# An encoder block on eight cores: where the Fourier gate's projection stands in the mixer stage, and which SBUF places the weight stream uses there

## The edit

The chunks and units of the Fourier gate (`gf0`, `gf1`) move from behind v to directly behind q, both in the stream and on TensorE. v's eight features are then computed in four groups of two, with the transposes of h between them. `positions(0)` and `positions(1)` move into the first and second softmax round, the two `fourier` stand together in the third, and `ga0` is split around the third round's scores. ScalarE and VectorE follow with their copies. kq, q_hi, p_turned, the transposed h and mem get other addresses; the place of k's chunk (24 KiB) is left out of the ring behind k, and those at 48 and 56 KiB in place of two others. Two places that lie in the first feed-forward's activations (`F + 8`, `F + 16`) take loads as soon as these are dead (`chunk_used` at `FIRST["k"]`), where before only the one at `hi_kib[0]` was added there, one chunk use later.

```diff
 _wide("q")
+_wide("gf")
 _chunks("v", (D_TILES, COLS))
-_wide("gf")
...
-TURNED_PLACES = 3, 4
+KQ_PLACE = 1
+TURNED_PLACES = 6, 7
...
-        if c not in JOINED.values() and not (c >= FIRST["k"] and b in TURNED_PLACES):
+        if c not in JOINED.values() and not (c >= FIRST["k"] and b in (KQ_PLACE, *TURNED_PLACES)):
...
-SLOT, BEFORE = places(RING, {FIRST["k"] - 1: 1, FIRST["q0"] + 1: 1, FIRST["q1"] + 1: 1, FIRST["f1"]: 1, FIRST["yf0"]: 3, FIRST["ya0"] + 1: 3,
-                             FIRST["ck0"]: 1, FIRST["out"] + 1: 1, FIRST["ffn2_0"] + 1: 1, FIRST["ffn2_2"] + 1: 1, FIRST["ffn2_8"] + 1: 1})
+SLOT, BEFORE = places(RING, {FIRST["k"] - 1: 1, FIRST["q0"] + 1: 1, FIRST["q1"] + 1: 1, FIRST["f1"]: 2, FIRST["ya0"] + 1: 5,
+                             FIRST["out"] + 2: 3, FIRST["ffn2_0"] + 1: 1, FIRST["ffn2_2"] + 1: 1, FIRST["ffn2_8"] + 1: 1})
+assert SLOT[FIRST["k"]] == KQ_PLACE
...
-        kq = at("kq", [P, 3, TOKENS], F)
-        head_a = at("head_a", [P, 3, TOKENS], F + 6)
+        kq = at("kq", [P, 3, TOKENS], 24)
+        head_a = at("head_a", [P, 3, TOKENS], 64)
...
-        h_turned = at("h_turned", [P, D_TILES, TOKEN_TILES, P], F + 32)
+        h_turned = at("h_turned", [P, D_TILES, TOKEN_TILES, P], 48)
...
-        p_turned = at("p_turned", [P, TOKEN_TILES, 2, 2, OWN], F + 16)
+        p_turned = at("p_turned", [P, TOKEN_TILES, 2, 2, OWN], F)
...
-        mem = at("mem", [P, D_TILES, MEM_LEN], F + 40)
+        mem = at("mem", [P, D_TILES, MEM_LEN], 8)
...
-        raw_kib = [16, 24, 32, F + 32, F + 40, 40, 48, 56, F + 24, hi_kib[2], hi_kib[3], hi_kib[0], X, X + 8,
-                   X + 16, F + 8, hi_kib[1], F, 8, F + 32, 0, F + 16, F + 40]
+        raw_kib = [16, 24, 32, F + 32, F + 40, 40, 48, 56, F + 24, hi_kib[2], hi_kib[3], F + 8, F + 16, X, hi_kib[0],
+                   X + 8, X + 16, hi_kib[1], 24, 48, 56, 0, F, 8]
...
-            ("chunk_used", HI_LAST[3] + 1), ("chunk_used", FIRST["k"] + 1), ("v_features", 1), ("v_features", 2),
-            ("v_features", 3), ("roped", 2), V_USED, ("k_lo", 2), ("h_turned", D_TILES), ("zt_full", 2),
+            ("chunk_used", HI_LAST[3] + 1), ("chunk_used", FIRST["k"]), ("chunk_used", FIRST["k"]), ("v_features", 1),
+            ("roped", 2), ("v_features", 2), ("v_features", 3), V_USED, ("k_lo", 2), ("zt_full", 1), ("zt_full", 2),
             ("scores", N_HEADS // 2), ("pv", N_KV), ("chunk_used", FIRST["cv"] + 1))))
 
...
-        MEM_WITH = SLOT.index(raw_kib.index(F + 32, RING))
+        MEM_WITH = SLOT.index(raw_kib.index(24, RING))
...
                 if c == MEM_WITH:
+                    sp.wait_ge(S["h_turned"], D_TILES)
                     sp.dma_start(mem[:, :, :], memT).then_inc(S["mem_loaded"], 16)
...
+            unit_out(U["gf0"])
             head_squares(1)
             head_root(1)
+            unit_out(U["gf1"])
             turned_high(0)
+            q_high(q_source, q_hi, (S["roped"], 2), S["q_hi"])
             turned_high(1)
-            q_high(q_source, q_hi, (S["roped"], 2), S["q_hi"])
             turned_high(2)
             turned_high(3)
-            v_out(0)
-            turned_high(4)
             act.wait_ge(S["h_turned"], 4)
             k_high(kq[:, 0:2, :], k_both, (S["roped"], 1), S["k_hi"])
-            for tt_ in range(1, TOKEN_TILES):
+            turned_high(4)
+            for tt_ in range(TOKEN_TILES):
                 v_out(tt_)
             turned_high(6)
...
             scale_probs(3)
-            unit_out(U["gf0"])
             o_rows(0)
             turned_even(2)
-            unit_out(U["gf1"])
             exponentials(4)
             exponentials(5)
             scale_probs(4)
             scale_probs(5)
+            z_rows_out()
             o_rows(1)
             turned_even(4)
-            z_rows_out()
             exponentials(6)
             exponentials(7)
             scale_probs(6)
             scale_probs(7)
+            unit_out(U["ga0"])
             o_rows(2)
-            unit_out(U["ga0"])
             z_turned_out()
...
             q_low_part(q_of, q_lo, q_hi, S["q_hi"], S["q_lo"])
+            k_low(kq[:, 0:2, :], k_both, S["k_hi"], S["k_lo"])
             turned_low(5)
             dve.wait_ge(S["own_turned"], 1)
             nc.vector.tensor_copy(h_tokens[:, :, :], own_turn_bank.rearrange("p (n c) -> p n c", c=COLS))\
                 .then_inc(S["h_tokens"], 1)
-            k_low(kq[:, 0:2, :], k_both, S["k_hi"], S["k_lo"])
...
-            zt_out(0)
             turned_low(7)
             row_maxima(0)
             row_maxima(1)
             row_inverse(0)
             row_inverse(1)
-            zt_out(1)
+            zt_out(0)
             turned_odd(1)
             row_maxima(2)
             row_maxima(3)
             row_inverse(2)
             row_inverse(3)
+            zt_out(1)
             turned_odd(3)
...
             combine(U["q0"])
+            unit(U["gf0"])
+            combine(U["q1"])
+            piece(U["gf1"], 0)
+            head_stat(1)
+            piece(U["gf1"], 1)
             pe.wait_ge(S["k_out"], 1)
             pe.wait_ge(*lo_ready(FIRST["v"]))
             pe.wait_ge(S["head_neg_half"], 1)
             for k in range(0, 2):
                 v_feature(k)
-            combine(U["q1"])
+            pe.wait_ge(S["taken"], 2)
+            turn_features(0)
+            pe.wait_ge(S["unit_out"], 4)
+            turn_features(1)
             for k in range(2, 4):
                 v_feature(k)
-            head_stat(1)
-            pe.wait_ge(S["taken"], 2)
-            turn_features(0)
-            pe.wait_ge(S["unit_out"], 2)
-            turn_features(1)
-            for k in range(4, D_TILES):
-                v_feature(k)
-            pe.wait_ge(S["taken"], 2)
             turn_features(2)
             turn_features(3)
-            turn_own()
+            for k in range(4, 6):
+                v_feature(k)
             turn_features(4)
             turn_features(5)
+            for k in range(6, D_TILES):
+                v_feature(k)
+            turn_own()
+            turn_features(6)
+            turn_features(7)
...
-                if g == 0:
-                    pe.wait_ge(S["zt_out"], 2)
...
-            positions(0)
-            turn_features(6)
-            turn_features(7)
-            piece(U["gf0"], 0)
             scores(0)
             scores(1)
-            positions(1)
+            positions(0)
             turn_probs(0)
             turn_probs(1)
             scores(2)
             scores(3)
-            piece(U["gf0"], 1)
             values(0)
-            unit(U["gf1"])
+            positions(1)
             turn_probs(2)
             turn_probs(3)
-            fourier(0)
             scores(4)
             scores(5)
+            fourier(0)
             fourier(1)
             values(1)
+            piece(U["ga0"], 0)
             turn_probs(4)
             turn_probs(5)
-            piece(U["ga0"], 0)
             turn_positions()
             scores(6)
             scores(7)
+            piece(U["ga0"], 1)
             values(2)
-            piece(U["ga0"], 1)
             piece(U["ga1"], 0)
             turn_probs(6)
             turn_probs(7)
```

More of the change, by code:

```diff
@@ L226, in encoder_block @@
         ff = at("ff", [P, max(PART_TILES), 2, TOKENS], F, F32R)
-        kq = at("kq", [P, 3, TOKENS], F)
-        head_a = at("head_a", [P, 3, TOKENS], F + 6)
+        kq = at("kq", [P, 3, TOKENS], 24)
+        head_a = at("head_a", [P, 3, TOKENS], 64)
         head_b = at("head_b", [P, 3, TOKENS], T)
         head_c = at("head_c", [P, 3, TOKENS], T + 6)
-        partner = at("partner", [P, 2, TOKENS], F + 12)
-        rope_cos = at("rope_cos", [P, TOKENS], F + 20)
-        rope_sin = at("rope_sin", [P, TOKENS], F + 22)
+        partner = at("partner", [P, 2, TOKENS], F)
+        rope_cos = at("rope_cos", [P, TOKENS], F + 4)
+        rope_sin = at("rope_sin", [P, TOKENS], F + 6)
         v_rows = at("v_rows", [P, TOKEN_TILES, N_KV, HEAD_DIM], X + 26)
-        h_turned = at("h_turned", [P, D_TILES, TOKEN_TILES, P], F + 32)
+        h_turned = at("h_turned", [P, D_TILES, TOKEN_TILES, P], 48)
         z_t = [at("z_t0", [P, 4, 2 * OWN], 98), at("z_t1", [P, 4, 2 * OWN], SM + 7)]
         k_both = at("k_both", [P, 2, 2, TOKENS], 0, F32R)
-        q_hi = at("q_hi", [P, D_TILES, 2, OWN], F + 20, F32R)
+        q_hi = at("q_hi", [P, D_TILES, 2, OWN], F + 4, F32R)
         q_lo = at("q_lo", [P, D_TILES, 2, OWN], T, F32R)
@@ L1772, in weight_stream @@
     fourier = column_chunks(a["w_fourier_branch"][0], BANK)
-    chunks += [*column_chunks(k), *blocks(q), *v, *blocks(gate_f), f0, f1, *ga, *fourier,
+    chunks += [*column_chunks(k), *blocks(q), *blocks(gate_f), *v, f0, f1, *ga, *fourier,
                *blocks(a["w_attn_branch"][0]), ck0, *(out[b] for b in (0, 2, 1, 3)), ck1, *column_chunks(a["w_cq"][0]),
```

## The program it belongs to

```python
h = x + 0.5 * swiglu(rmsnorm(x, g_ffn1), w1_gate, w1_up, w1_down)
n = rmsnorm(h, g_mix)
q, k, v, f, gate_f, gate_a = split(n @ w_in)
y_f = fourier_mixer(f) @ w_fourier_branch        # real part of a 2-D FFT: positions x 128 channels
y_a = gqa_axial_attention(q, k, v, q_gain, k_gain, tables) @ w_attn_branch   # 16 q heads, 4 kv heads
h = h + (sigmoid(gate_f) * y_f + sigmoid(gate_a) * y_a) @ w_out
h = h + memory_cross_attention(rmsnorm(h, g_cross), rmsnorm(mem, g_mem), w_cq, w_ck, w_cv, w_co)
h = h + 0.5 * swiglu(rmsnorm(h, g_ffn2), w2_gate, w2_up, w2_down)
out = rmsnorm(h, g_final)
```

## Where the time went without the edit

| what | value |
|---|---|
| time, median of 3 runs | 561.08 us (560.85 to 561.86) |
| the profiled execution's own time | 560.27 us |
| its span, slowest core | 558.2 us (all cores 557.3 to 558.2) |
| granted TensorE clock, mean | 0.998 to 0.999 |
| TensorE busy | 550.9 us, 99% |
| VectorE / ScalarE / GpSimd busy | 232.9 / 172.7 / 18.4 us |
| weight loads busy on TensorE's load side | 434.7 us |
| DMA moved | 105.79 MB, mean 190 GB/s |
| share of PE in the chain that ended last | 97% |

### One profiled run, no edit

The page is one execution under the profiler, slowest core; times in us unless marked ns, Lnnn a source line. Parts: engine busy times, 40 slices in busy tenths (PEclk is TensorE's granted clock), DMA queues, the critical chain, the costliest instruction groups (busy, mean ns, idle before and its releaser), DMA issues.

```text
span 558.2 us, 7144 instructions; the slowest of 8 cores (557.3 to 558.2 us)
## 1 busy us (share of the span) xinstructions
PE 550.9 (99%) x3099; PEld 434.7 (78%) x3099; DVE 232.9 (42%) x271; ACT 172.7 (31%) x216; POOL 18.4 (3%) x29
## 2 busy tenths in 40 slices
PE   9999999999999999999999999999999999999996
PEld 7888888888888888888888888886986667866664
DVE  3857443532442543442235427568852222221111
ACT  3745322411122232321024014443573530231120
POOL 0000000000000000000000000010000900000000
PEclk9999999999999999999999999999999999999999
DMA  8969322422432242233244734357999999999994
GB/s 236 331 220 260 117 76 81 143 79 76 114 112 75 81 141 81 75 112 96 58 114 141 203 107 150 112 153 200 331 323 318 345 341 343 343 336 324 335 345 151
DMA packets 16878, 105.79 MB, mean 190 GB/s; under 512 B 2128, under 2 KB 2768, under 8 KB 5328
## 3 DMA queue, kind: packets, MB, share of 16 engines
q1 hardware_dynamic: 16128, 104.41, 58.4%
q10 hardware_dynamic: 720, 0.94, 0.5%
HBM read 105.08 MB, written 0.26 MB: 189 GB/s over the span
## 4 chain that ended last, share of the span: by engine, by line
PE 97%; DMA 1%; ACT 1%; DVE 0%; issue 0%; SPq 0%; DVEq 0%; ACTq 0%
PE ps_b L1390 18%; PE ps_a L397 7%; PE ps_a L399 7%; PE ps_a L398 7%; PE ps_b L397 7%; PE ps_b L399 7%; PE ps_b L398 6%; PE ps_d L399 4%; PE ps_c L399 4%; PE ps_c L397 4%; PE ps_c L398 4%; PE ps_d L397 4%; PE ps_d L398 4%; PE ps_a L1528 1%; PE ps_a L1643 1%; PE ps_a L1539 1%
## 5 line engine op out<-in xcount | busy, mean ns | idle before, releaser
L541 ACT ACTIVATE w_hi<-raw 128x2048 fp32r<-128x2048 f32 (+1 forms) x33 | 61.1, 1857 | 73.8 <-PE ps_c L399 35.8
L865 DVE TENSOR_TENSOR w_lo<-raw,w_hi 128x2048 fp32r<-128x2048 f32 (+1 forms) x33 | 73.2, 2218 | 1.5 <-ACT w_hi L541 1.3
L397 PE MATMUL ps_a<-x_parts,w_hi 128*128 128x512 f32 x160 | 62.6, 392 | 0.0
L399 PE MATMUL ps_a<-x_parts,w_lo 128*128 128x512 f32 x160 | 62.3, 389 | 0.0
L398 PE MATMUL ps_a<-x_parts,w_hi 128*128 128x512 f32 x160 | 62.3, 389 | 0.0
L397 PE MATMUL ps_b<-x_parts,w_hi 128*128 128x512 f32 x144 | 56.0, 389 | 0.0
L398 PE MATMUL ps_b<-x_parts,w_hi 128*128 128x512 f32 x144 | 56.0, 389 | 0.0
L399 PE MATMUL ps_b<-x_parts,w_lo 128*128 128x512 f32 x144 | 56.0, 389 | 0.0
L1390 PE MATMUL ps_b<-raw,scaled 128*64 128x256 f32 (+1 forms) x448 | 48.7, 373 | 0.0
L1390 PEld LDWEIGHTS ps_b<-raw,scaled 128*64 128x64 f32 x448 | 32.0, 137 | 14.0 <-issue 1.2
L865 DVE TENSOR_TENSOR up_t<-ps_b,row_factor 128x1024 f32<-128x1024 f32 x10 | 12.2, 1223 | 67.2 <-PE ps_b L399 67.2
(11 more groups left out here) (257 smaller groups left out, 825.6 us busy)
## 6 DMA issues: line engine op xcount, KB each, us to landing
raw<-stream SPq DMA_DIRECT2D x89, 1024.0 KB, 11.8
raw<-stream SPq DMA_DIRECT2D x4, 768.0 KB, 5.4
first_raw<-stream SPq DMA_DIRECT2D x3, 768.0 KB, 13.1
h<-xT SPq DMA_DIRECT2D x3, 512.0 KB, 13.5
mem<-memT SPq DMA_DIRECT2D x1, 1024.0 KB, 14.4
raw<-stream SPq DMA_DIRECT2D x2, 512.0 KB, 32.2
h<-xT SPq DMA_DIRECT2D x2, 256.0 KB, 4.6
first_raw<-stream SPq DMA_DIRECT2D x1, 384.0 KB, 6.9
```

Source lines behind the costliest of these rows:

```text
L397: nc.tensor.matmul(out, a[0], b[0], start=start, stop=False)
L399: return nc.tensor.matmul(out, a[1], b[0], start=False, stop=stop)
L541: return nc.scalar.activation(out, in_, ACT.Copy, scale=scale)
L865: return nc.vector.tensor_tensor(out, a, b, op)
```

## Expected

TensorE was taken to bound the kernel. 561.08 + 0.3 (wait) + 0.2 (seams) - 0 (loads) = 561.6 us at worst; vanishing waits take back 0.2 to 0.4, so 561.3 us, 8 in 10 between 560.4 and 562.3.

## On the chip

Run time stayed within half a per cent, up by 0.15%.

The changed kernel took 562.25 us (median of 20 executions), the kernel before, beside it, 561.35 us (20 executions). The ratio is 1.0015, 95% interval 1.0008 to 1.0022: slower by 0.84 us, between 0.45 and 1.2 us. The forecast was 561.3 us and within 0.2%. The time lies in the stated range (560.4 to 562.3 us), at its upper edge, and the change of 0.15% lies inside the bound, though its interval reaches just past it. The slowdown is real and larger than my sum.

The account below looks back on a forecast made before the run.

Parts of the forecast that it names:

- What bounds the kernel: Whole kernel: TensorE, busy 550.9 of 558.2 us; no less computed, so only gaps and small seam costs can change.
- The loads: DMA hole at 376 to 380 us: filled, stream up to 4 us earlier, off the path, 0 us gained.
- One new wait in the third softmax round, 0.3 us: Third round's scores directly behind the transposes, waiting for ScalarE's copy of the turned probabilities: a second gap, 0.3 us added.
- Seams, 0.1 to 0.3 us, with 0.2 us in the sum: Lone pieces: one pair joined (gf0), two split (gf1, and ga0 from ga1), costing 0.1 to 0.3 us more.
- Small waits that vanish may take back 0.2 to 0.4 us.: Other small waits, no place named: their vanishing may take back 0.2 to 0.4 us from 561.6 us.
- the strongest way to a slower time: First scores behind v: copies of v, k, h queue up, TensorE waits 1 to 2 us, 562.6 us; slower chance 0.18.

## Looking back

### Why the prediction was right, and where its sum was wrong

The forecast was 561.3 us (560.4 to 562.3) and a change within 0.2%. The kernel took 562.25 us, 0.05 us inside the range, and the change was 0.15%. What bounds the kernel and what the loads do was foreseen; three of the terms that make the time were too small or missing, and an allowance that stood on nothing made the sum smaller still. That the time still fell inside was in part luck.

The main cause of the slower time is TensorE's new order in the mixer stage, not the loads. That stage, from the first matmul of q to the first of the Fourier branch's unit, went from 70.63 to 72.26 us on every core. With three details of the order undone (a Fourier product back between the turned probabilities and the scores of the third round, the two pieces of gf1 joined, ScalarE's copy of the second h tile ahead of q's parts), and the gate still ahead of v and the loads still early, it took 71.21 us, and the time fell to 561.23 us, a timed ratio of 1.0002 to the kernel before (0.9992 to 1.0012).

- **What bounds the kernel.** The forecast took TensorE's order as the bound: no work is removed, so only gaps and seams can change. That was right. From the Fourier branch to the last norm all cores took 102.67 us in both kernels.
- **The loads.** They were said to fill the idle stretch of the DMA engines at 376 to 380 us and to gain nothing. They filled it (264 GB/s in place of 0), the stream ended 2 to 3 us sooner, and with the two loads made late again the time was 562.22 against 562.25 us. Right.
- **One new wait in the third softmax round, 0.3 us.** It came. With one Fourier product put back between the turned probabilities and the scores, the stage was 0.40 us shorter. The term counted the gap only (TensorE's wait table has 0.3 us for one such wait before the change) and left out what comes behind it: after the wait the first scores matmul takes 0.50 us where it takes 0.23 us in a row. The two Fourier products in a row gave back about 0.2 us of that.
- **Seams, 0.1 to 0.3 us, with 0.2 us in the sum.** This step was mis-sized, and its rule was wrong. I took any lone piece for a seam, from 1.88 us for a lone piece and 3.45 us for two in a row; but that pair stood behind `values`, and behind a 128-column group a pair takes 3.60 us. The trace shows that what costs is a change between matmuls of 128 and of 64 columns: a piece takes 1.88 us behind a 128-column group and 1.73 us behind `values`, which has 64 columns too; a turn of q takes 0.37 us behind a piece and 0.22 us behind v. So ga0 (split around `scores(6)` and `scores(7)`, which are the fourth round's) and ga1, with `values` between them, cost nothing for being split (their four pieces took 7.21 us before and 7.22 after). gf1, split by the heads' statistic, cost 0.37 us: undoing all three details gave 1.05 us, and undoing the Fourier order and ScalarE's order alone gave 0.40 and 0.28. With gf1 joined and nothing else undone the stage stayed at 72.26 us, since the later statistic then delayed ScalarE's copy of the second h tile.
- **Left out: the turn of the fourth h tile.** It waited for ScalarE's copy of the second, which had been put behind 2.6 us of q's copies. With that copy ahead of them again the stage was 0.28 us shorter. The forecast did name copies that queue up in a fixed order as the strongest way to a slower time, but looked for them at the first scores and at 1 to 2 us.
- **"Small waits that vanish may take back 0.2 to 0.4 us."** This failed. By the chain only the turn of z got clearly shorter, by 0.15 us, against 1.8 us of growth elsewhere. The allowance stood on no row. Without it the sum gave 561.6 us; with the three terms as measured (0.40, 0.28, 0.37) it gives 562.1 us.

TensorEngine Tiling (Array Packing) of the Trainium skill, under Key Properties, says that changing the tiling mode drains TensorE. This trace agrees: about 0.15 us on the way into the 64-column shape (1.88 against 1.73 us for a piece) and 0.15 to 0.2 us on the way out (0.37 against 0.22 us for a turn of q, 1.06 against 0.86 us for the statistic).

Two things stay open. With the three details undone the stage is still 0.58 us longer than before. By the chain this is spread over the turn of q1 and the heads' statistic, which now stand behind 64-column pieces (0.15 and 0.19 us), the second position transform behind `values` (0.2 us), and the first Fourier product (3.61 in place of 3.44 us), which now follows that transform closely; VectorE's copy of the transform ended only 0.06 us before it. The turn of z gives 0.14 us back. No run took these apart, and none put the old SBUF addresses back; away from the seams the groups take the same time in both kernels (two features of v 2.87 us, a position transform behind the scores 3.57 us).

And the timed ratio gives 0.84 us (0.45 to 1.2) for a stage that is 1.63 us longer in every core of the profiles. Part of this is that the time counts the slowest core. With the new order kept and the two early loads made late again (12 executions; ratio 1.0018, 1.0009 to 1.0027) the mean core took 559.32 us, as in the changed kernel's own executions, against 557.88 us for the kernel before beside it: 1.44 us longer. The slowest core took 560.01 against 558.89 us, 1.1 us longer. The part of the kernel ahead of the stage varies by 2 us between cores and executions (its end stood at 378.6 to 380.6 us in these traces), and the slowest core is mostly the one where it was longest. Taken over the mean core too, the run with three details undone is 0.43 us longer than the kernel before (558.33 against 557.90 us), near the 0.58 us of its stage, so it isn't as fast as the kernel before; the timed ratio was too coarse to show that. Where the last 0.15 to 0.2 us go is not shown.

### What to carry to other kernels

When TensorE is busy all the time, put groups of 64-column matmuls next to each other: each separate stay in the narrow shape cost about 0.3 us here, however many groups it held. Keep another group between transposes and the scores that reuse their PSUM bank (0.40 us), and follow each engine's fixed order two or three steps on, since a copy that is moved can hold back a turn far from it (0.28 us). Loads that started about 4 us earlier were worth nothing here, where TensorE's waits showed none on DMA.

### What the runs showed of the hardware

- At a change between the wide shape (128 columns) and the narrow one (64) the next weight load did not start ahead of its matmul. These are TensorE's weight loads in the changed kernel, around a turn of q between two narrow groups, and around a piece behind `values` (start us, us, engine, line, what [idle before]); the counts x5 and x6 are those of the stretch that was read:

```profile
390.06 0.20 PEld L1415 LDWEIGHTS ps_d<-ident,unit_sb 128*128 128x128 f32 x2 [0.39 <-issue]
390.43 0.41 PEld L1392 LDWEIGHTS ps_b<-raw,x_own 128*64 128x64 f32 x5 [0.17 <-issue]
...
437.89 0.47 PEld L1392 LDWEIGHTS ps_b<-raw,x_own 128*64 128x64 f32 x6
```

  At these two changes of shape the first weight load begins only with its own matmul (390.06, 390.43), behind an idle 0.39 and 0.17 us of the load side. Between two narrow groups it began at 437.89 us, ahead of its matmul at 438.00 us, with no idle time.
- The stage took the same time on all eight cores to within 0.05 us in every kernel, though the DMA engines were busy nearly all the time from about 388 us on. Lengths between two marks in a trace resolved effects of 0.3 us that a timed ratio of 12 or 20 executions did not.
- A short wait can be missing from the wait table: the wait of the fourth h tile's turn, whose removal gave 0.28 us, showed only as a start-to-start time of 0.66 in place of 0.44 us.
